# Differential attention, spatial gating and SwiGLU layer on eight cores: rows dealt to a batch's two cores in alternate blocks of 128, adaLN columns straight from the sums, four ring buffers, another order of gating, queries and transposes

### Which function is being tuned?

```python
mod = silu(c) @ w_ada + b_ada                      # (B, 6*1024)
sh1, sc1, g1, sh2, sc2, g2 = split(mod, 6)
h = x * (1 + sc1) + sh1
q, k, v, z = split(h @ w_in, [512, 1024, 1536])    # w_in: 1024 x 2560
# differential attention, causal, 4 heads, two softmax maps of width 64 each, v of width 128
a = (softmax(q1 k1^T / 8) - lam * softmax(q2 k2^T / 8)) @ v
a = rms_norm(a, subln_g) * 0.8
# chunked causal spatial gating, chunks of 128 rows, 4 groups of 128 channels
u, vs = split(gelu(z), 2)
g_out = u * (tril(w_s) @ layer_norm(vs) + b_s)
mixed = concat(a, g_out) @ w_out
x = layer_norm(2**0.25 * x + (1 + g1) * mixed, ln1)
h = x * (1 + sc2) + sh2
f = (silu(h @ w_gate) * (h @ w_up)) @ w_down       # width 2816
x = layer_norm(2**0.25 * x + (1 + g2) * f, ln2)
```

### Which lines change?

Rows of a sequence are dealt in blocks of 128: one core takes the even blocks, the other the odd ones, and a slot is four own and four partner blocks. A partner block with a lower number in the slot than the own one is then visible on both cores, a higher one on neither, and only the block of the same number differs between the cores; it is masked by a tile `allB` (all 0 or all -30000) added through the identity as the triangle is. Batches of the slot's own keys get shorter, and the exponential has no bias any more.

Beside that: four of the six adaLN parts no longer go through a broadcast row (`mf`) but are summed over partitions into columns directly (`mt`); the ring has four buffers; a slot's queries are loaded as soon as they are stored and their buffer is free; the spatial gating's matmuls (`s`) stand between the query projections instead of the value projections, and the next slot's x is modulated during the value projections; own-block K is taken out of PSUM by ScalarE instead of VectorE; the FFN's transposes (`t`) alternate with its last down projections; small constants are loaded later and lambda is computed after slot 0's projections; and filler groups take the bank that was given out longest ago among those not open. The diff, cut to its core:

```diff
...
                 for c in chunks:
                     if not entries or entries[-1] != (j, h, c):
                         entries.append((j, h, c))
-                    own = 1 if (c == j and half == 0) else 2
-                    parts = [(8 * c, own), (8 * c + 4, 2)]
-                    run += [(i, pairs, len(entries) - 1) for i, pairs in (parts if half == 0 else parts[::-1])]
-                for k, (i, pairs, en) in enumerate(run):
-                    batches.append((j, h, half, i, pairs, en, k == 0, k == len(run) - 1))
+                    parts = [(8 * c, 8 * c + 2), (8 * c + 4, 8 * c + 6)]
+                    if c == j:
+                        parts = [(8 * c, 8 * c + 4)] if half == 0 else [(8 * c, 8 * c + 4), (8 * c + 2, 8 * c + 6)]
+                    run += [(starts, len(entries) - 1) for starts in parts]
+                for k, (starts, en) in enumerate(run):
+                    batches.append((j, h, half, starts, en, k == 0, k == len(run) - 1))
     return batches, entries
 BATCHES, ENTRIES = key_runs()
-PAIR0 = [sum(b[4] for b in BATCHES[:n]) for n in range(len(BATCHES) + 1)]
 FIRST = [min([n for n, b in enumerate(BATCHES) if b[0] == j], default=0) for j in range(NSLOT)]
-ENTRY0 = [min(n for n, b in enumerate(BATCHES) if b[5] == en) for en in range(len(ENTRIES))]
-ENTRY1 = [max(n for n, b in enumerate(BATCHES) if b[5] == en) for en in range(len(ENTRIES))]
+ENTRY0 = [min(n for n, b in enumerate(BATCHES) if b[4] == en) for en in range(len(ENTRIES))]
+ENTRY1 = [max(n for n, b in enumerate(BATCHES) if b[4] == en) for en in range(len(ENTRIES))]
 def two(*step):
...
 def mod_steps(i):
-    return ([("mc", i, kc) for kc in range(8)] + [("mb", i), ("mf", i, 0), ("mf", i, 1)]
-            + ([("mt", i)] if PARTS[i] not in (2, 5) else []))
+    return ([("mc", i, kc) for kc in range(8)] + [("mb", i)]
+            + ([("mf", i, 0), ("mf", i, 1)] if PARTS[i] in (2, 5) else [("mt", i)]))
 def z_tail(j):
...
 def kvz(j, tail):
     zn1, zn2, sg = tail
-    out = x_steps(j, 1, 0, 8) + x_steps(j, 0, 0, 8) if j == 0 else []
+    out = x_steps(j, 1, 0, 8) if j == 0 else []
     for h in range(4):
-        out += two("k", j, 1, h) + (x_steps(j, 0, 2 * h, 2 * h + 2) if j > 0 else [])
+        out += two("k", j, 1, h) + x_steps(j, 0, 2 * h, 2 * h + 2)
     out += [("kst", j, 1)]
     for h in range(4):
         out += two("k", j, 0, h) + zn1[h:h + 1]
-    out += [("kst", j, 0)] + ([("lam",), ("ws",), ("lam2",)] if j == 0 else [])
+    out += [("kst", j, 0)]
     for tb in range(4):
         out += two("v", j, 1, tb) + zn2[tb:tb + 1]
     out += [("vst", j, 1)]
     for tb in range(4):
-        out += two("v", j, 0, tb) + sg[tb:tb + 1]
-    out += sg[4:] + [("vst", j, 0)]
+        out += two("v", j, 0, tb) + (x_steps(j + 1, 1, 2 * tb, 2 * tb + 2) if j + 1 < NSLOT else [])
+    out += [("vst", j, 0)]
     for h in range(4):
-        out += two("q", j, h) + (x_steps(j + 1, 1, 2 * h, 2 * h + 2) if j + 1 < NSLOT else [])
-    out += [("qst", j)]
+        out += sg[h:h + 1] + two("q", j, h)
+    out += sg[4:] + [("qst", j)]
     return out + [("zv", j, tb) for tb in range(4)] + [("zu", j, g) for g in range(4)]
...
 def stage_t(j):
     return [("t", j, kc) for kc in range(8)]
+
+
+def down_and_t(j):
+
+    t, d = stage_t(j + 1), down(j, 6) + down(j, 7)
+    out = []
+    for k in range(6):
+        out += [t[k], d[k]]
+    return out + t[6:]
 def stage_gu(j):
...
             out += [("ml", j + 2)]
         if 1 <= g < 5:
             out += [("ln1b", j + 1, g - 1)]
-    return out + stage_t(j + 1) + down(j, 6) + down(j, 7)
+    return out + down_and_t(j)
 def attention(n0, n1):
     out, ends = [], {}
-    for n, (j, h, half, i, pairs, en, first, last) in enumerate(BATCHES):
+    run = collections.Counter(b[:3] for b in BATCHES)
+    for n, (j, h, half, starts, en, first, last) in enumerate(BATCHES):
         if last:
-            short = j == 0
-            for kind, at in (("epb", 1), ("epc", 1), ("epd", 1 if short else 2), ("ep2", 2 if short else 3)):
-                ends.setdefault(n + at, []).append((kind, j, h, half))
+
+            length = run[BATCHES[n + 1][:3]] if n + 1 < len(BATCHES) else 3
+            at = {1: (1, 1, 1, 1, 2), 2: (1, 1, 1, 2, 3)}.get(length, (1, 1, 2, 3, 5))
+            for kind, k in zip(("epb", "epc", "epd", "ep2"), at):
+                ends.setdefault(n + k, []).append((kind, j, h, half))
             if half == 1:
-                ends.setdefault(n + (3 if short else 5), []).extend([("fin", j, h), ("mst", j, h)])
+                ends.setdefault(n + at[4], []).extend([("fin", j, h), ("mst", j, h)])
     for n in range(n0, n1):
-        j, h, half, i, pairs, en, first, last = BATCHES[n]
+        j, h, half, starts, en, first, last = BATCHES[n]
         out.append([("u", n)] + ends.get(n, []))
-        if j + 1 < NSLOT and n == FIRST[j + 1] - 3:
-            out[-1].append(("ql", j + 1))
         if last:
             out[-1].append(("ep1", j, h, half))
     return out
...
         order += mod_steps(i)
     none = ([], [], [])
     order += kvz(0, none)
-    order += [("ql", 0)]
+    order += [("ql", 0), ("ring",), ("lam",), ("ws",), ("lam2",)]
     first = kvz(1, z_tail(0))
     casts = [("cast", n) for n in range(20)]
     cut = first.index(("vst", 1, 1)) + 1
     order += first[:cut] + [("att",)]
-    order += weave(attention(0, 6), spread(first[cut:], casts[:2], 4))
+    order += weave(attention(0, 5), spread(first[cut:], casts[:2], 4))
     rest = []
     for j in range(2, NSLOT):
         rest += kvz(j, z_tail(j - 1))
     mods = [s for i in range(2, 6) for s in mod_steps(i)]
     rest = spread(rest, casts[2:], 5)
     rest = spread(rest, mods, 3)
-    order += weave(attention(6, 148), rest + [("tr1",)])
+    order += weave(attention(5, 136), rest + [("tr1",)])
     zn1, zn2, sg = z_tail(NSLOT - 1)
     a0 = stage_a(0)
-    fill = zn1 + [("pad",)] * 6 + zn2 + a0[:10] + sg[:2] + a0[10:] + sg[2:] + [("ml", 1)]
-    fill += [("pad",), ("ln1b", 0, 0), ("ln1b", 0, 1), ("pad",), ("ln1b", 0, 2), ("ln1b", 0, 3), ("pad",)] + stage_t(0) + [("tr2",)]
+    fill = zn1 + [("pad",)] * 6 + zn2 + a0 + [("ml", 1)] + sg[:2]
+    fill += [("pad",), ("ln1b", 0, 0), ("ln1b", 0, 1)] + sg[2:4] + [("pad",), ("ln1b", 0, 2), ("ln1b", 0, 3)] + sg[4:] + [("pad",)]
+    fill += stage_t(0) + [("tr2",)]
     for j in range(NSLOT - 1):
         fill += stage_gu(j)
         if j + 1 < NSLOT - 1:
             fill += stage_a(j + 1) + stage_dt(j)
-    order += weave(attention(148, len(BATCHES)), fill)
+    order += weave(attention(136, len(BATCHES)), fill)
     last = NSLOT - 1
     d = [down(last - 1, g) for g in range(8)]
     order += [("tail",)] + d[0] + [("epb", last, 3, 1), ("epc", last, 3, 1), ("epd", last, 3, 1)] + d[1]
     order += [("ep2", last, 3, 1), ("fin", last, 3), ("mst", last, 3), ("ml", last)] + d[2] + d[3] + stage_a(last) + d[4]
-    order += [("ln1b", last, 0), ("ln1b", last, 1)] + d[5] + [("ln1b", last, 2), ("ln1b", last, 3)] + stage_t(last)
-    order += d[6] + d[7] + stage_gu(last)
+    order += [("ln1b", last, 0), ("ln1b", last, 1)] + d[5] + [("ln1b", last, 2), ("ln1b", last, 3)]
+    order += down_and_t(last - 1) + stage_gu(last)
     for g in range(8):
         order += down(last, g)
         if g >= 4:
             order += [("ln2a", last, g - 4)]
         if g >= 5:
             order += [("ln2b", last, g - 5), ("yst", last, g - 5)]
-    return order + [("ln2b", last, 3), ("yst", last, 3)]
+    order += [("ln2b", last, 3), ("yst", last, 3)]
+    for j in range(1, NSLOT):
+
+        order.insert(max(order.index(("qst", j)), order.index(("u", FIRST[j - 1] + 2))) + 1, ("ql", j))
+    return order
 def group_key(step):
...
     return None, False, False
+def by_act(key):
+    return key[0] in EVAC_ACT or (key[0] == "t" and key[2] % 2 == 1) or (key[0] == "k" and key[2] == 0)
+
+
 def group_tables(order):
     number, bank, evac, before = {}, {}, {}, {}
     count = {"a": 0, "d": 0}
-    holder = {}
+    holder, open_ = {}, set()
     few, many = [6, 7], [6, 7, 0, 1, 2, 3, 4, 5]
-    rot, turn = many, 0
+    rot = list(many)
     for step in order:
         if step[0] == "att":
-            rot, turn = few, 0
+            rot = list(few)
         if step[0] == "tail":
-            rot, turn = many, 0
+            rot = list(many)
             for b in range(6):
                 holder.pop(b, None)
         key, begins, ends = group_key(step)
         if key is None:
             continue
         if begins:
-            bank[key] = rot[turn % len(rot)]
-            turn += 1
-            before[key] = holder.get(bank[key])
-            holder[bank[key]] = key
+            b = [x for x in rot if x not in open_][0]
+            rot.remove(b)
+            rot.append(b)
+            bank[key] = b
+            open_.add(b)
+            before[key] = holder.get(b)
+            holder[b] = key
         if ends:
+            open_.discard(bank[key])
             number[key] = len(number) + 1
```

(137 more changed lines are left out.)

### What does the profiler show before the change?

The page is one execution under the profiler, slowest core; times in us unless marked ns, Lnnn a source line. Parts: engine busy times, 40 slices in busy tenths (PEclk is TensorE's granted clock), DMA queues, the critical chain, the costliest instruction groups (busy, mean ns, idle before and its releaser), DMA issues.

```text
span 2725.5 us, 57187 instructions; the slowest of 8 cores (2700.8 to 2725.5 us)
## 1 busy us (share of the span) xinstructions
PE 2453.3 (90%) x20700; PEld 1363.9 (50%) x20700; DVE 1321.1 (48%) x2673; ACT 1316.0 (48%) x1454; POOL 522.0 (19%) x392
## 2 busy tenths in 40 slices
PE   2877898889888699999999999999989999999896
PEld 1334454445455355555555555555545555555443
DVE  4266584665655533544444444443434344344564
ACT  0323445455455366555556555555555555565010
POOL 0021120220221212005002300500230050014044
PEclk9898899999999899999999999999999999999998
DMA  8956777758534735445635644564454436355352
GB/s 217 270 133 170 167 173 184 209 161 209 160 112 142 246 127 164 160 150 164 213 134 163 216 169 140 166 212 145 153 187 163 168 118 224 123 185 183 122 186 85
DMA packets 179928, 461.79 MB, mean 169 GB/s; under 512 B 17478, under 2 KB 55110, under 8 KB 159948
## 3 DMA queue, kind: packets, MB, share of 16 engines
q1 hardware_dynamic: 103052, 303.44, 33.8%
q10 hardware_dynamic: 73728, 135.30, 16.5%
q0 software_dynamic: 2880, 19.40, 4.7%
HBM read 431.20 MB, written 65.67 MB: 182 GB/s over the span
## 4 chain that ended last, share of the span: by engine, by line
PE 73%; DVE 8%; DMA 8%; issue 4%; ACT 3%; SPq 2%; POOL 1%; ACTq 1%; DVEq 0%; POOLq 0%
PE pst L843 21%; PE pst L725 17%; PE pst L854 10%; PE pst L707 10%; PE pst L824 3%; DMA Kr<-KTs 2%; PE pst L776 2%; PE pst L783 2%; PE pst L804 2%; PE pst L790 2%; PE pst L797 2%; ACT PT L899 2%; DMA R<-w_in 1%; DMA QT<-Qs 1%; PE pst L831 1%
## 5 line engine op out<-in xcount | busy, mean ns | idle before, releaser
L899 ACT ACTIVATE PT<-pst 128x1024 bf16<-128x1024 f32 x992 | 961.0, 1022 | 713.0 <-PE pst L707 711.3
L843 PE MATMUL pst<-R 128*128 128x512 bf16 x2816 | 653.4, 381 | 15.7 <-DVE R L1176 10.3
L725 PE MATMUL pst<-Vr,PT 128*128 128x129 bf16 x8832 | 616.1, 223 | 10.8 <-DMA Vr<-Vs 8.2
L725 PEld LDWEIGHTS pst<-Vr,PT 128*128 128x128 bf16 x8832 | 515.0, 99 | 136.5 <-issue 136.3
L707 PE MATMUL pst<-QT,Kr 64*128 64x256 bf16 x4480 | 367.7, 277 | 52.4 <-DMA QT<-Qs 20.7
L843 PEld LDWEIGHTS pst<-R 128*128 128x128 bf16 x2816 | 265.3, 98 | 297.4 <-issue 27.0
L854 PE MATMUL pst<-R 128*128 128x512 bf16 x1408 | 321.8, 379 | 3.3 <-DVE R L1176 2.4
L707 PEld LDWEIGHTS pst<-QT,Kr 64*128 64x128 bf16 x4480 | 169.4, 95 | 297.1 <-issue 274.8
L1168 DVE SCALAR_TENSOR_TENSOR R<-R,pst 128x512 f32<-128x512 f32 x176 | 120.8, 686 | 323.6 <-ACT R L953 322.9
L1236 POOL TENSOR_TENSOR small<-small 128x2 f32<-128x2 f32 x64 | 47.4, 741 | 1059.7 <-DVE small L1112 1059.7
L953 ACT ACTIVATE R<-pst 128x512 f32<-128x512 f32 x176 | 105.1, 597 | 240.5 <-PE pst L843 232.9
(11 more groups left out here) (108 smaller groups left out, 2077.3 us busy)
## 6 DMA issues: line engine op xcount, KB each, us to landing
Vr<-Vs ACTq DMA_DIRECT2D x256, 260.0 KB, 4.8
Kr<-KTs ACTq DMA_DIRECT2D x256, 256.0 KB, 4.3
R<-wg_b SPq DMA_DIRECT2D x40, 1024.0 KB, 6.4
R<-wu_b SPq DMA_DIRECT2D x40, 1024.0 KB, 7.2
R<-xT SPq DMA_DIRECT2D x128, 256.0 KB, 10.8
R<-wd_b SPq DMA_DIRECT2D x32, 1024.0 KB, 6.7
R<-w_ada SPq DMA_DIRECT2D x48, 512.0 KB, 7.0
R<-wo_b SPq DMA_DIRECT2D x16, 1024.0 KB, 6.9
```

The costliest lines, as they stand in the source:

```text
L725: ins = e.matmul(out=Oacc(m, tb), lhsT=PT[n % 2][:, pair, m, t, tb * 128:(tb + 1) * 128], rhs=Vr[r][:, (i + 2 * pair + t) % 8, 0:129], sta ...
L843: ins = e.matmul(out=bk, lhsT=tile_of(wk, j, fg)[:, kc, fl * 128:(fl + 1) * 128], rhs=hT2[:, kc, :], start=(kc == 0), stop=(kc == 7))
L899: e.activation(out=dst, in_=src, func=AF.Exp, scale=0.125).then_inc(p_rdy, 1)
```

### How long did it take before?

| | before |
|---|---|
| median of 3 runs (lowest, highest) | 2738.06 us (2730.11, 2777.83) |
| the profiled execution's own time | 2727.05 us |
| its span, slowest core (fastest core) | 2725.5 us (2700.8) |
| TensorE matmuls busy | 2453.3 us, 90% |
| TensorE weight loads busy | 1363.9 us, 50% |
| VectorE busy | 1321.1 us, 48% |
| ScalarE busy | 1316.0 us, 48% |
| GpSimd busy | 522.0 us, 19% |
| adaLN broadcast matmuls in float32 (line 759) | 24 records, 15.8 us busy |
| adaLN transposes into columns (line 767) | 64 records, 10.9 us busy |
| chain that ended last | PE 73%, DVE 8%, DMA 8%, issue 4%, ACT 3% |

### Did it help?

The edit saved 3.4% of the run time.

| | before | after |
|---|---|---|
| median | 2739.24 us (6 runs) | 2645.16 us (6 runs) |
| ratio, with 95% interval | | 0.9662 (0.9642 to 0.9682), 3.4% or some 92 us faster |
| the profiled execution's own time | 2727.05 us | 2641.09 us |
| its span, slowest core (fastest core) | 2725.5 us (2700.8) | 2639.5 us (2629.1) |
| TensorE matmuls busy | 2453.3 us | 2403.4 us |

A forecast was written before the change was run, and what follows sets the result against it. The prediction took TensorE, busy for 90% of the span, to bound the kernel. Its terms summed to -73 us, of which it took 61, giving 2677 us with a range from 2635 to 2715.

The forecast's parts named there:

- TensorE is the bound: Whole kernel: TensorE is busy for 90% of the span, so its work removed and idle time closed count.
- evictions of K: Projections: VectorE gives up 32 evictions of K, so projections wait less for it, -5 us.
- waits that return as others: TensorE's ordered list: closed waits often come back as others, so 61 of the 73 us were taken.
- Gating behind more projections: Spatial gating: its matmuls waited 24.9 us for GpSimd's norm; behind more projections most of it goes, -20 us.
- The fourth ring buffer: Loads of K and V: a fourth buffer takes most of the 8.1 us on K and as much on V, -10 us.
- Early queries: Attention's queries: loaded early, they take away their 20.7 us of waits, -18 us.
- The dealing's work: Attention: 128 score and 384 value matmuls fewer, 256 mask matmuls more, together only -12 us.
- AdaLN's broadcasts: AdaLN: broadcasts lose 16 of 24 records, about -10 us, some where TensorE waited anyway, so -7 us.
- The start, 6 us late: Slot 0's projections: ScalarE evicts own K after ten casts of w_in, pushing half the value projections behind that, +6 us.
- Transposes between down projections: FFN: transposes placed between down projections hide their 7.0 us, -7 us.

### Why was the prediction right, and which of its sizes were off?

The main cause of the 92 us is that waits of TensorE in the part of the program where projections and early attention are woven (150 to 1000 us) were closed by the new order and the earlier loads: TensorE was idle there for 83.1 us instead of 132.7, and its granted clock was higher. Shown: the change without its new dealing of rows took 2660.05 us on a chip where the kernel before took 2728.19, ratio 0.9764, some 64 us. The new dealing alone made the kernel slower, 2741.49 us, ratio 1.0061. Together they give 0.9662. Taken back out of the changed kernel one at a time, the early load of the queries is worth 49 us, the gating's new place 22, and the fourth ring buffer 14.

**Where the 86 us between the two profiled spans are.** Attention's first scores start at 172.4 us instead of 164.2, so 8.2 us are lost there. From then to the end the kernels take 2467.1 and 2561.3 us, 94.2 less: TensorE's idle time in it fell by 53.8 us (202.8 to 149.0) and its busy time by 40.4 (2358.5 to 2318.1). Of the busy time, 14.6 us are attention's matmuls by the run with the old dealing put back (value 611.9 against 581.1, scores 364.3 against 354.3, masks +26.2), and 4.0 are adaLN's broadcast matmuls. The other 22 us are left by subtraction: the same matmuls kept TensorE busy for less time. The rows bear it out. The values of both blocks, 512 matmuls in both kernels, take 123.4 us instead of 129.7, and all groups that can be compared in this way, attention's by the run with the old dealing, are together 21 us shorter (left out are the transposes and down projections, which alternate in the changed kernel, so that their rows overlap).

**TensorE is the bound; the waits named are closed.** Right. The forecast took 60 us of waits (gating 20, queries 18, ring 10, transposes 7, evictions of K 5), 12 for the dealing's work and 7 for adaLN's broadcasts, less 6 for a later start, in sum 73, and held 12 of them back for waits that return as others. Measured in the same terms it is 53.8 us of idle time, 14.6 and 4.0 of work, less 8.2 of a later start, in sum 64, close to the 61 that were left. The three waits that closed (GpSimd 24.9 us, queries 20.7, K and V from 17.0 to 1.7) are together 60.9 us, more than the 48 priced for them; it is less in the end because others grew. What the forecast had no term for is the 22 us above.

**Gating behind more projections, 20 us.** Right: with the gating put back to its old place (and the next slot's x with it), the kernel took 2654.86 us, 22 us more, and the wait for GpSimd was 27.1 us again.

**The fourth ring buffer, 10 us.** Right within the noise: with three, 14 us more, and 18.7 us of waits for K instead of 1.7.

**Early queries, 18 us.** The mechanism was right and the size was taken from the wrong kernel. Before, the waits for queries were 20.7 us; with the new dealing and the old place of the load they are 53.0 to 53.8 us. About half of the growth is one wait, at slot 4, of 8.4 us before and 22.6 to 25.8 then: with fewer batches in each slot, slot 4's first batch comes 8 batches instead of 12 behind the point where the filler turns to the FFN, and its load stands behind the FFN's loads on SyncE's queue. Loaded late in the changed kernel, the queries cost 49 us. A term read from the trace of before holds for the batches of before; the change moved the batches.

**The dealing's work, 12 us.** The busy time was right (14.6 us); doubled masks, at 102 ns of busy time each where the forecast took 100, give back 26.2 us of the 40.8 that the other matmuls save. Its worth in time was not a number of its own: +17 us on the old order, where it lengthens the waits for queries and K, and -28 us (some 8 either way) on the new one. The prediction added terms as if each stood alone. Why it is 28 rather than 15 on the new order isn't settled; 20 us would still lie in the interval.

**AdaLN's broadcasts, 7 us.** The busy time removed was 11.5 us (15.8 to 4.3), but 7.5 of it lie in the start, where TensorE waits anyway; 4.0 are left behind it. The first projection did come 5.0 us earlier (58.6 us instead of 63.6), as forecast, and the wait of 26.2 us in the next item ate that.

**The start, 6 us late.** The position was right: attention starts 8.2 us later (164.2 to 172.4 us), with TensorE waiting 26.2 us for ScalarE, whose eviction of slot 0's K stands behind ten casts of w_in, which themselves wait for the loads of w_in. With that eviction given back to VectorE the kernel took 2635.79 us, ratio 0.9667, no faster. VectorE then stood 30.9 us at x of the next slot, and attention began only 5 us earlier. What a start earlier in full would give is not shown.

**Transposes between down projections, 7 us.** The wait before the transposes fell from 24.1 to 16.7 us, but the waits before the gate and up projections grew from 15.7 to 27.2 us. The second is not the transposes' doing alone, since it was 21.6 us with only the dealing changed. No gain of this part is shown; it was not run by itself. Nor were own-block K taken out by ScalarE in the later slots (5 us forecast; the waits before the K, V and query projections, the 26.2 us of the start left out, fell from 39.9 to 33.2 us), the columns straight from the sums, the later small loads and the new choice of banks.

**The step that failed: no term for the clock.** The forecast counted only work removed and idle time, and the same matmuls took 22 us less. In the stretches from 150 to 1000 us the granted clock was 0.87, 0.96, 0.97, 0.94 and 0.91 before and 0.94, 0.99, 0.99, 0.98 and 0.94 after; at 1.00 it is 2.4 GHz, and the low level is half of it. One less the clock, times the length of each stretch, gives 56 us before and 25 after, so at most 31 us are won by the clock there, less what of the low clock falls into idle time. That leaves room for the 22, and with them the 64 us above make the 86 between the profiled spans. The clock as the cause of these 22 us is argued from the granted clock and the shorter matmuls; no run changed the clock alone.

**The 22 us do not hang on any single wait that was tested.** With the queries loaded late, TensorE waited 53.8 us more, its longest wait was 25.8 us, and the score matmuls right behind that took 414 ns instead of a mean of 274. Yet its busy time was 2402.6 us against 2403.4, and the kernel took 49 us more, less than the waits. In the 27 us around the longest wait the granted clock was 0.50, which costs an idle engine nothing; in the 8 us behind it, it was 0.61. The gating's wait of 27.1 us was worth 22, and 17.0 us more of waits for K were worth 14. Which of the many waits before lowered the clock under work stays open.

The Trainium skill, "TensorE: Matmul & The Clock Gate", section "What's actually happening", says that "the default state is throttled, and activity releases the throttle"; by that rule the trace agrees, with 0.94 where TensorE was busy for 149.2 of 160 us and 0.85 where it was busy for 117.0.

The same page of the Trainium skill, section "HAM oscillation — how this bites in real kernels", prices time at 1.2 GHz at half of it, as the 31 us above do; the records' busy time shows 22, and the measurement decides.

### What carries over to other kernels?

A wait that a change closes on the bounding engine is worth about its length, or somewhat less: 49 us for 53.8, 22 for 27.1 and 14 for 17.0 here. When many are closed at once, compare also the busy time of matmuls that stay the same and the granted clock of the same stretches: here they gave back another 22 us. Price a wait by the schedule that the change makes, not by the one it replaces: here the waits for queries, 20.7 us before, were worth 49, since fewer batches in each slot left the loads less time and put the longest behind a block of others on an in-order queue. And a part that saves work can cost time by itself when it shortens the time that loads have to land, so test it together with the earlier loads.

### What was not expected of the hardware and its queues?

- A wait of 26.2 us of TensorE in the start, one of the two longest, gave nothing that could be measured when it was removed: ScalarE, VectorE and the loads took its place (30.9 us of VectorE at a load of x, 17.3 us of TensorE behind it), and the ratio stayed at 0.9667 against 0.9662.
- A long wait lowered the mean clock and cost no more than itself: with late queries the slowest core's granted clock fell from 0.979 to 0.971 and its busy time stayed the same, as most of the low clock fell into the wait.
- The issue of four loads of the norms' rows, each one row of 1024 values for all partitions, took 15.3 us of SyncE's queue (841.4 to 856.7 us), and what stood behind them came as late.
